# Six modulation products of each RWKV round at other hops, and the spread key norms in another ring of banks

**Profile.** The page is one execution under the profiler, slowest core; times in us unless marked ns, Lnnn a source line. Parts: engine busy times, 40 slices in busy tenths (PEclk is TensorE's granted clock), DMA queues, the critical chain, the costliest instruction groups (busy, mean ns, idle before and its releaser), DMA issues. The chain is left out here.

```text
span 1871.8 us, 36727 instructions
## 1 busy us (share of the span) xinstructions
PE 1720.3 (92%) x15227; PEld 952.1 (51%) x15227; DVE 746.6 (40%) x1918; ACT 510.7 (27%) x977; POOL 55.2 (3%) x45
## 2 busy tenths in 40 slices
PE   5879999999987889999999998998989999999996
PEld 2446766666665454443444434775554444444342
DVE  5757787877773343110101102757654101011011
ACT  3254465546532121111111112132121111111111
POOL 0001100110000000000000001000000000000001
PEclk9989999999988989999999999999989999999999
DMA  9023333433445579999999995225439999999993
GB/s 323 1 62 112 110 109 110 135 109 109 120 136 171 224 322 423 427 430 427 430 427 430 428 371 180 91 90 203 167 150 425 427 429 428 429 429 428 429 402 124
DMA packets 105464, 504.19 MB, mean 269 GB/s; under 512 B 15840, under 2 KB 60656, under 8 KB 79472
## 3 DMA queue, kind: packets, MB, share of 16 engines
q1 hardware_dynamic: 104064, 501.93, 67.6%
q10 hardware_dynamic: 1264, 0.33, 0.1%
HBM read 501.13 MB, written 1.09 MB: 268 GB/s over the span
## 5 line engine op out<-in xcount | busy, mean ns | idle before, releaser
L2035 DVE TENSOR_TENSOR arena<-banks,arena 128x512 f32<-128x512 f32 x32 | 22.1, 692 | 660.0 <-PE banks L1847 660.0
L1847 PE MATMUL banks<-arena 128*64 128x512 f32 x1024 | 226.3, 594 | 10.0 <-DMA arena<-in_moe_w_up 10.0
L1869 PE MATMUL banks<-arena 128*64 128x512 f32 x1024 | 226.8, 595 | 3.3 <-ACT arena L1966 3.3
L1838 PE MATMUL banks<-arena 128*64 128x512 f32 x1024 | 225.3, 592 | 3.3 <-DVE arena L1958 3.3
L786 PE MATMUL banks<-arena 128*128 128x512 f32 (+1 forms) x384 | 157.9, 549 | 1.8 <-DVE arena L1323 1.8
L1847 PEld LDWEIGHTS banks<-arena 128*64 128x64 f32 x1024 | 81.7, 137 | 152.4 <-issue 152.4
L1838 PEld LDWEIGHTS banks<-arena 128*64 128x64 f32 x1024 | 74.2, 137 | 147.8 <-issue 144.2
L1869 PEld LDWEIGHTS banks<-arena 128*64 128x64 f32 x1024 | 70.7, 137 | 154.4 <-issue 150.7
L1960 ACT ACTIVATE arena<-banks,arena 128x128 f32<-128x128 f32 x128 | 48.1, 456 | 334.2 <-PE banks L1827 334.2
L1827 PEld LDWEIGHTS banks<-arena 128*128 128x128 f32 x1024 | 118.4, 194 | 28.1 <-issue 24.3
L1827 PE MATMUL banks<-arena 128*128 128x128 f32 x1024 | 124.5, 280 | 3.5 <-DVE arena L2030 3.5
(11 more groups left out here) (407 smaller groups left out, 2430.0 us busy)
## 6 DMA issues: line engine op xcount, KB each, us to landing
arena<-in_moe_w_gate SPq DMA_DIRECT2D x64, 2048.0 KB, 14.9
arena<-in_moe_w_up SPq DMA_DIRECT2D x64, 2048.0 KB, 17.1
arena<-in_moe_w_down SPq DMA_DIRECT2D x64, 2048.0 KB, 12.7
arena<-in_ada_w SPq DMA_DIRECT2D x128, 192.0 KB, 3.0
arena<-in_ada_w SPq DMA_DIRECT2D x64, 256.0 KB, 3.6
arena<-in_rw_wrkv SPq DMA_DIRECT2D x24, 512.0 KB, 5.3
arena<-in_hy_w_in SPq DMA_DIRECT2D x6, 2048.0 KB, 8.5
arena<-in_ada_w SPq DMA_DIRECT2D x8, 1024.0 KB, 17.4
```

What stands on the lines that cost most here:

```text
L1838: mm = pe.matmul(G[j * CAP:(j + 1) * CAP, :], xT[:, t, j * CAP:(j + 1) * CAP], wg[par][j][:, t], start=(t == 0), stop=(t == KT - 1))
L1847: mm = pe.matmul(U[j * CAP:(j + 1) * CAP, :], xT[:, t, j * CAP:(j + 1) * CAP], wu[j][:, t], start=(t == 0), stop=(t == KT - 1))
L1869: mm = pe.matmul(bank[j * CAP:(j + 1) * CAP, :], hT[:, t, j * CAP:(j + 1) * CAP], wd[j][:, t, half * 512:(half + 1) * 512], start=(t == 0) ...
L2035: dve.tensor_tensor(h, U[:, :], sg, ALU.mult).then_inc(h_ready, 1)
```

**Timings so far.**

| what | value |
| --- | --- |
| time, median of 3 runs | 1870.62 us (1866.27 to 1872.58) |
| the profiled execution's own time, and its span | 1873.74 us, 1871.8 us |
| TensorE busy | 1720.3 us, 92% of the span |
| VectorE, ScalarE busy | 746.6 us, 510.7 us |
| TensorE busy from 300 to 350 us, inside the rounds | 45.91 of 50 us, granted clock 1.00 |
| TensorE busy from 550 to 600 us, the last round | 35.61 of 50 us, granted clock 0.86 |
| TensorE's waits for the weights of the modulation (L253), 115 to 660 us | 9.8 us in 9 waits, the longest 2.3 us |

**Task.**

```python
cond_x = jax.nn.silu(c)
...
# modulation: cond @ ada_w[layer] + ada_b[layer], six rows of 1024 per layer
...
kk = heads((k * k_k).astype(F32))
kk = kk / jnp.maximum(jnp.linalg.norm(kk, axis=-1, keepdims=True), 1e-12)
...
def step(S, inp):
    r_t, w_t, k_t, v_t, a_t, b_t = inp
    sa = jnp.einsum('zbhvk,zbhk->zbhv', S, a_t)
    S = S * w_t[..., None, :] + sa[..., None] * b_t[..., None, :] + v_t[..., None] * k_t[..., None, :]
    return S, jnp.einsum('zbhvk,zbhk->zbhv', S, r_t)
```

**Patch.** Other hops for the six products, and another ring for the spread norms.

The products `h0` to `h5` go from the hops 2, 7, 11, 14, 18 and 21 to 9, 11, 13, 15, 17 and 23, on TensorE and (with `h2` one hop later) on VectorE. Their loads are issued at the hops 9, 11, 13, 15, 21 and, for the next round's first, at the end of the round, ahead of what else the queue does at that hop. The spread norms go from the OPEN ring ("inv") to the INVERSE ring ("pn"), and `key_products` from hop 22 to hop 20 on VectorE.

```diff
@@ open_order
-        order += [(m, u) for u in ("h0", "wy0", "wy1") if chain]
+        order += [(m, u) for u in ("wy0", "wy1", "h0") if chain]
+        order += [(m + 1, u) for u in ("v",) if now]
         order += [(m, u) for u in ("h1",) if chain]
-        order += [(m + 1, u) for u in ("v",) if now]
-        order += [(m, u) for u in ("h2",) if chain]
         order += [(m + 1, u) for u in ("bc", "kc", "vc") if now]
         order += [(m - 1, u) for u in ("rows",) if behind]
+        order += [(m, u) for u in ("h2",) if chain]
...
-        order += [(m + 2, u) for u in ("norm", "inv") if early]
+        order += [(m + 2, u) for u in ("norm",) if early]
+        order += [(m + 2, u) for u in ("rg",) if early]
         order += [(m, u) for u in ("h5",) if chain]
-        order += [(m + 2, u) for u in ("rg",) if early]
@@ inverse_order
-        order += [(m + 1, u) for u in ("z1c", "s1c", "s2c", "z2c", "xc") if now]
+        order += [(m + 1, u) for u in ("z1c", "s1c", "s2c") if now]
+        order += [(m + 2, u) for u in ("pn",) if early]
+        order += [(m + 1, u) for u in ("z2c", "xc") if now]
@@ block.sync
-                if 0 <= m < CH:
-                    later.load(sp, m, 0, open_done, open_dve)
+                if m == 0:
+                    later.load(sp, 0, 0, open_done, open_dve)
                 for slot in range(SLOTS):
+                    if 0 <= m < CH and slot in (9, 11, 13, 15, 21):
+                        later.load(sp, m, (9, 11, 13, 15, 21).index(slot) + 1, open_done, open_dve)
+                    if 0 <= m < CH - 1 and slot == SLOTS - 1:
+                        later.load(sp, m + 1, 0, open_done, open_dve)
...
-                    if 0 <= m < CH and slot in (3, 8, 12, 15, 19):
-                        later.load(sp, m, (3, 8, 12, 15, 19).index(slot) + 1, open_done, open_dve)
@@ block.tensor
             def spread_norms(n):
-                bank = open_bank(n, "inv")
+                bank = inverse_bank(n, "pn")
...
-                mm.then_inc(open_done, 1)
+                mm.then_inc(inv_done, 1)
@@ the hops of TensorE (the six products alone)
                     if chain and slot == 2:
                         level_one_z(m, 1)
-                        modulate(m, 0)
-                    if chain and slot == 7:
-                        modulate(m, 1)
+                    if chain and slot == 9:
+                        modulate(m, 0)
                     if now and 9 <= slot < 12:
                         project(n, "v", ((0, 1, 2), (3, 4, 5), (6, 7))[slot - 9])
                     if chain and slot == 11:
-                        modulate(m, 2)
+                        modulate(m, 1)
...
+                    if chain and slot == 13:
+                        modulate(m, 2)
-                    if chain and slot == 14:
-                        modulate(m, 3)
+                    if chain and slot == 15:
+                        modulate(m, 3)
                     if early and 15 <= slot < 18:
                         project(q, "k", ((0, 1), (2, 3, 4), (5, 6, 7))[slot - 15])
+                    if chain and slot == 17:
+                        modulate(m, 4)
-                    if chain and slot == 18:
-                        modulate(m, 4)
-                    if chain and slot == 21:
-                        modulate(m, 5)
+                    if chain and slot == 23:
+                        modulate(m, 5)
@@ block.vector
             def unit_keys(n):
-                dve.wait_ge(open_done, OPEN.done(n, "inv"))
-                bank = s.psum[OPEN.bank(n, "inv")]
-                dve.scalar_tensor_tensor(kk, kT, vec(4, n), bank[:, :], ALU.mult, ALU.mult).then_inc(open_dve, 1)
+                dve.wait_ge(inv_done, INVERSE.done(n, "pn"))
+                bank = s.psum[INVERSE.bank(n, "pn")]
+                dve.scalar_tensor_tensor(kk, kT, vec(4, n), bank[:, :], ALU.mult, ALU.mult).then_inc(inv_dve, 1)
...
                     if chain and slot == 14:
-                        modulate(m, 3)
+                        modulate(m, 2)
...
-                    if early and slot == 22:
+                    if early and slot == 20:
                         key_products(q)
```

More of the change, by code:

```diff
@@ L589, in before @@
         return (self.kind[i], self.nth[i]) if i >= 0 else (None, 0)
-OPEN = BankUses(open_order(), 0, 2, lambda name: name in ("ys", "inv") or name[0] == "h")
+OPEN = BankUses(open_order(), 0, 2, lambda name: name == "ys" or name[0] == "h")
 INVERSE = BankUses(inverse_order(), 2, 3, lambda name: name[0] in "zp")
@@ L1582, in _ @@
                         row_means(m - 1)
-                    if chain and slot == 2:
-                        modulate(m, 0)
                     if chain and slot == 3:
```

**After the run.** The edit cost 2.3% of the run time.

The changed kernel takes 1914.29 us in the median of 4 runs (1911.29 to 1917.77), the kernel before 1870.34 us: 44 us more, a ratio of 1.0234 with a 95% interval of 1.0209 to 1.0259. The profiled execution of the changed kernel is its fastest, 1911.29 us with a span of 1909.4 us; its span is 37.6 us longer than that of the kernel before (1871.8 us).

What follows compares the result with a forecast made beforehand. In-order TensorE work in the eight rounds was taken as the bound: 1.0 + 1.3 + 0.5 - 1.3 = 1.5 us a full round, 9 us for six, plus 4 us for the last two: 13 us on 1870.6, so 1883 us (1867 to 1898).

Steps and rivals of the forecast that it cites:

- one set of weight tiles makes each load wait for the product before it: In the rounds, one weight buffer serves all six products, so a load starts only when the product before has ended.
- hops 13 and 15 are too near: Hops 11 to 13 give about 5.0 us and 13 to 15 about 3.0 us, less than the loads need.
- eight projection products hide a load: Hops 9 to 11 and 15 to 17 hold eight projection products each, which hide the load of about 6 us.
- these loads need 6 and 4.4 us, hence waits of 1.0 and 1.3 us: Loads for hops 13 and 15: about 6 and 4.4 us needed, giving waits of 1.0 and 1.3 us per full round.
- only waits gained or lost on TensorE count: In the eight rounds, in-order TensorE work sets the end; a moved instruction costs nothing, only waits gained or lost count.
- the last two rounds cost 4 us: The last two rounds lack the key projection that should cover hops 15 to 17; 4 us added for both.
- the product taken from hop 7 leaves a wait of 0.5 us: At hop 7 the product ran 1.08 us while VectorE finished; without it about half returns as a wait, 0.5 us.
- 0.9 us of weights' waits and 0.4 us by the norms' ring are saved in each round: Per full round, 0.9 + 0.4 us saved: sixth product's load issued six hops before hop 23, norms out of open ring.
- the way to the faster side: At hops 13 and 15 the chain's own waits let weights land in time: about 1862 us; chance of faster 0.18.

**Why the prediction was wrong in its size.**

The prediction was 1883 us, slower by 13 us, with a range up to 1898 us. The time is 1914.29 us, slower by 44 us. The direction and the place of the cost were right, the size was not.

The main cause of the outcome is that TensorE waits for the modulation's weights at hops 13 and 15, where the change put products only two hops behind the one before, and in the last two rounds at hops 11 and 17 too: 47.6 us of waits for these weights in the profiled execution, against 9.8 us before the change, and a lower clock behind them, worth some 12 us. With the weights loaded only once, so that every product multiplies the first load's tiles, the changed kernel took 1855.6 us and the kernel before 1850.7 us. So 37.7 of the 44 us come with the loads: 58.7 us in the changed kernel, for waits, clock and traffic together, less the 21.0 us that the loads already cost before. That it is the distance and not the traffic alone is shown by the kernel with three products moved further apart and every load kept: 1891.8 us, 22.5 us less.

Point by point:

- **That one set of weight tiles makes each load wait for the product before it, and that hops 13 and 15 are too near:** right. In the round looked at, TensorE had 4.9 us of other work between the second and the third product and 2.9 us between the third and the fourth, where the prediction read 5.0 and 3.0 us. That eight projection products hide a load was right as well: in the full rounds no product waited for weights at hops 11 and 17.
- **That these loads need 6 and 4.4 us, hence waits of 1.0 and 1.3 us** (4.4 less 3.0 is 1.4): this is the step of the sum that failed first. From the end of one product to the start of the next it took 6.8 and 6.2 us in the mean of the six full rounds, and the waits were 2.0 and 2.6 us, 27.9 us in all instead of 13.8. The term that was too small is the landing of the load's last part: the sum took the median of all parts, 3.0 us, but a load is complete when the fourth of its four parts has landed. For the load at hop 15 that was 4.0 to 4.5 us after its own issue in all six rounds, for the load at hop 13 3.4 to 3.7 us. The trace of the kernel before already had it: in the load that the prediction read (297.80 us) the first part took 2.4 and the last 3.8 us. In three of the six rounds one of the four issues for hop 15 also took 1.1 to 1.5 us for 0.43.
- **That only waits gained or lost on TensorE count:** wrong. The matmuls of six full rounds, 33 fewer than before, kept TensorE busy 10.6 us longer, at a mean clock of 0.96 for 1.00. With two otherwise useless matmuls ahead of the third and the fourth product of each round the kernel took 1902.4 us, 12 us less. The prediction had no term for the clock.
- **That the last two rounds cost 4 us:** they cost 9.5 us, with 19.7 us of waits for weights (6.3 us before). They lack the projections that hide a load at hops 15 to 17. With three products moved on to hops 15, 17 and 21, the full rounds lost 24.7 of their extra 31.8 us, and the last two kept 16.5 us of waits; that kernel took 1891.8 us.
- **That the product taken from hop 7 leaves a wait of 0.5 us:** 0.9 us were measured (5.4 us in six waits behind VectorE). It can be a part of the 4.9 us by which the changed kernel is slower when neither reloads weights; how that rest divides is not shown.
- **That 0.9 us of weights' waits and 0.4 us by the norms' ring are saved in each round:** the waits taken away were 3.5 us in six rounds, 0.6 us a round, since one round had been read for all. No product waits at hop 23 any more. With the norms' ring and the key products alone changed, the kernel took 1869.1 us, a ratio of 0.9983 (0.9963 to 1.0002), from which no saving can be told.

That the weights land in time because the scan's waits stretch hops 13 and 15, the way to the faster side, did not happen: both hops waited for weights in every one of the six full rounds. Something did stretch the work before hop 15 in three of them. There the clock had fallen behind the wait at hop 13 already (0.66 over the next 5 us), and the work between the two products took 4.1 to 4.5 us instead of 2.9; the wait at hop 15 was then 1.5 to 2.3 us, against 3.1 to 3.6 us in the other three. So a part of the late landing shows as slow matmuls and not as a wait.

A second set of weight tiles would be the usual cure, and the Trainium skill names it in "Trainium Kernel Development and Optimization", section Best Practices (double-buffer, so that transfer and computation overlap). No run here shows it: the stage has 183 free columns by the kernel's own allocation, and the tiles want 2,048.

**What to carry to other kernels.**

Where one buffer is loaded again and again, the distance between two uses is what counts, not the number of uses: add up the wait of the queue, every issue, and the landing of the last part rather than of the median one, and hold it against the work that stands between the two uses in each round, the last rounds too. A wait of some microseconds on TensorE costs more than its own length when the matmuls behind it run at the lower clock; test this by filling the wait with matmuls of no use. Leaving out the transfer in both kernels, with the order of the work kept, tells the price of the loads (waits, clock and traffic together) from the price of the order; moving the uses apart, with every load kept, tells the waits from the traffic.

**What the runs showed of the hardware.**

- Of the six waits at hop 15 of the changed kernel's full rounds, the three of 3.05, 3.48 and 3.55 us were followed by products of 1.51 us instead of 0.87, and the granted clock was 0.50, 0.50 and 0.71 over the 5 us behind them, in a stage that held 1.00 in the mean before the change. After three of the waits at hop 13 (1.77, 1.86 and 2.02 us) it was 1.00, 1.00 and 0.96 over 5 us; after the other three (1.98, 2.04 and 2.59 us) it was 0.66. With matmuls put into the waits the mean over the six rounds was 1.00. The Trainium skill describes this in "TensorE: Matmul & The Clock Gate", section "HAM oscillation — how this bites in real kernels": in its example the wait for a transfer lowers the clock, and the next burst starts slow. The trace agrees, with 0.50 in the 5 us behind the wait of 3.05 us and 12 us for the whole kernel.
- Four loads of 192 KB issued one behind the other, 0.33 to 0.43 us apart, did not land with equal delays: 2.4, 2.5, 3.3 and 3.8 us after their own issue in the kernel before. In the changed kernel, where the second of the four took 1.30 us to issue, it was 2.7, 3.3, 2.7 and 4.1 us. Why the last one takes longest was not tried.
